# A hybrid attention layer: one x tile at a time in the front, x tiles 4 and 5 behind the key weights, query weights behind x tile 3, unit ends as reciprocal and product

## The edit

On ScalarE (and in the order of the front for all engines) steps A and B of one tile now follow each other; before, A of the next tile stood between them. SyncE gives out the loads of x tiles 4 and 5, and of those behind them, once the third of the four pieces of the key weights has landed; GpSimd gives out the load of the query weights once x tile 3 has landed. In attention a unit's end on VectorE is a reciprocal of the sums and one product into one of three buffers, without the gate; for compressed units with importances the product also covers these, and the separate `imp` step goes away. GpSimd multiplies by the gate and adds. The gates' sigmoid is finished on ScalarE by a logarithm and a second exponential (before, VectorE added one and each unit multiplied the sums by the result ahead of the reciprocal). Compressed units use two PSUM banks instead of three by turns. Some small buffers move.

```diff
-    order += [('A', 0), ('B', 0), ('A', 1), ('B', 1), ('A', 2)]
+    order += [('A', 0), ('B', 0), ('A', 1), ('B', 1)]
     for i in range(16):
-        if i + 3 < 16:
-            order.append(('A', i + 3))
+
         if i + 2 < 16:
-            order.append(('B', i + 2))
+            order += [('A', i + 2), ('B', i + 2)]
...
-        wb, cb = o_bank(at_, len(wl) + 1), o_bank(at_ + 1, 3)
+        wb, cb = o_bank(at_, len(wl) + 1), o_bank(at_ + 1, 2)
         ct = unit([([(0, 0, 512)], [])], 'cmp', 65 if tg < 2 else 97, cb, g=g, hl=hl, tg=tg)
         wt = unit(wl, 'win', 65, wb, g=g, hl=hl, tg=tg)
         tiles.extend(wt[:1] + ct + wt[1:])
-        if tg >= 2:
-            wt[2]['post'].append(('imp', ct[0]['u']))
...
+        NTMP = 3
+        tmpos = [cv.alloc([4, 97], F32) for _ in range(NTMP)]
...
-            act.activation(out=ga, in_=ga, func=AF.Exp, scale=-1.0).then_inc(gate_exp, 1)
+
+            act.activation(out=ga, in_=ga, func=AF.Exp, scale=-1.0)
             step.inc(act.activation(out=spx.rearrange('p (h i) -> p i h', h=8), in_=gates[:, :, 24:32], func=AF.Exp, scale=-1.0))
             step.wait_ge()
             act.activation(out=spx, in_=spx, func=AF.Ln, bias=1.0).then_inc(decay_set, 1)
+            step.inc(act.activation(out=ga, in_=ga, func=AF.Ln, bias=1.0))
+            step.wait_ge()
+            act.activation(out=ga, in_=ga, func=AF.Exp, scale=-1.0).then_inc(gate_set, 1)
 
...
-            w.wait_ge(gate_exp, 1)
-            dve.tensor_scalar(out=ga, in0=ga, scalar1=1.0, scalar2=None, op0=ALU.add).then_inc(gate_set, 1)
-
             n_post = 0
 
-            def reciprocal_of_sums(ob):
-                r = rec[n_post % 2]
-                step.inc(dve.reciprocal(out=r, in_=Obv[ob][:, :, 64]))
+            def unit_end(u):
+
+                ob, tg = u['bank'], u['tg']
+                r, den = rec[n_post % 2], Obv[ob][:, :, 64]
+                w.wait_ge(valued, u['end'])
+                if u['kind'] == 'cmp' and tg == 0:
+                    step.inc(dve.tensor_scalar(out=r, in0=den, scalar1=1e-30, scalar2=None, op0=ALU.max))
+                    step.wait_ge()
+                    step.inc(dve.reciprocal(out=r, in_=r))
+                else:
+                    step.inc(dve.reciprocal(out=r, in_=den))
+                if u['kind'] == 'fox':
+                    nv, c = 64, 512 + (2 * u['p'] + u['a']) * 64
+                    to = otm[:, 4 * tg:4 * tg + 4, c:c + 64]
+                else:
+
+                    nv = 97 if u['kind'] == 'cmp' and tg >= 2 else 64
+                    to = tmpos[add_no[u['u']] % NTMP][:, :, 0:nv]
+                    w.wait_ge(added, add_no[u['u']] - NTMP)
                 step.wait_ge()
-                return r
-
-            def unit_end(u):
-                ob, tg = u['bank'], u['tg']
-                w.wait_ge(valued, u['end'])
-                if u['kind'] == 'fox':
-                    r = reciprocal_of_sums(ob)
-                    c = 512 + (2 * u['p'] + u['a']) * 64
-                    dve.tensor_tensor(out=otm[:, 4 * tg:4 * tg + 4, c:c + 64], in0=Obv[ob][:, :, 0:64], in1=r.unsqueeze(2).to_broadcast([128, 4, 64]), op=ALU.mult).then_inc(unit_out, 1)
-                    return
-                c = u['g'] * 4 + u['hl']
-                fs = fsc[n_post % 2]
-                ginv = gates[:, 4 * tg:4 * tg + 4, {'cmp': 0, 'sel': 8, 'win': 16}[u['kind']] + c]
-                den = Obv[ob][:, :, 64]
-                w.wait_ge(gate_set, 1)
-                if u['kind'] == 'cmp' and tg == 0:
-                    step.inc(dve.scalar_tensor_tensor(out=fs, in0=den, scalar=1e-30, in1=ginv, op0=ALU.max, op1=ALU.mult))
-                else:
-                    step.inc(dve.tensor_tensor(out=fs, in0=den, in1=ginv, op=ALU.mult))
-                step.wait_ge()
-                step.inc(dve.reciprocal(out=fs, in_=fs))
-                step.wait_ge()
-                if u['kind'] == 'cmp':
-                    to = otm[:, 4 * tg:4 * tg + 4, c * 64:(c + 1) * 64]
-                else:
-
-                    to = tmpos[add_no[u['u']] % 2]
-                    w.wait_ge(added, add_no[u['u']] - 2)
-                dve.tensor_tensor(out=to, in0=Obv[ob][:, :, 0:64], in1=fs.unsqueeze(2).to_broadcast([128, 4, 64]), op=ALU.mult).then_inc(unit_out, 1)
-
-            def importance(u):
-                ob, tg, g = u['bank'], u['tg'], u['g']
-                w.wait_ge(valued, u['end'])
-                r = reciprocal_of_sums(ob)
-                if u['hl'] == 0:
-                    to = impacc[:, 4 * tg - 8:4 * tg - 4, g, :]
-                else:
-                    to = tmpi[imp_add_no[u['u']] % 2]
-                    w.wait_ge(imp_added, imp_add_no[u['u']] - 2)
-                dve.tensor_tensor(out=to, in0=Obv[ob][:, :, 65:97], in1=r.unsqueeze(2).to_broadcast([128, 4, 32]), op=ALU.mult).then_inc(imp_out, 1)
+                dve.tensor_tensor(out=to, in0=Obv[ob][:, :, 0:nv], in1=r.unsqueeze(2).to_broadcast([128, 4, nv]), op=ALU.mult).then_inc(unit_out, 1)
...
             load('KV')
+
+            w.wait_ge(x_in[3], 16)
             load('QN')
...
+                    g, tg, tmp = u['g'], u['tg'], tmpos[add_no[a[0]] % NTMP]
+                    c = g * 4 + u['hl']
+                    gate = gates[:, 4 * tg:4 * tg + 4, {'cmp': 0, 'sel': 8, 'win': 16}[u['kind']] + c].unsqueeze(2).to_broadcast([128, 4, 64])
+                    dst = otm[:, 4 * tg:4 * tg + 4, c * 64:(c + 1) * 64]
+                    w.wait_ge(gate_set, 1)
                     w.wait_ge(unit_out, unit_no[a[0]])
-                    pool.tensor_tensor(out=dst, in0=dst, in1=tmpos[add_no[a[0]] % 2], op=ALU.add).then_inc(added, 1)
-                elif kind == 'imp' and a[0] in imp_add_no:
-                    u = units[a[0]]
-                    dst = impacc[:, 4 * u['tg'] - 8:4 * u['tg'] - 4, u['g'], :]
-                    w.wait_ge(imp_out, imp_no[a[0]])
-                    pool.tensor_tensor(out=dst, in0=dst, in1=tmpi[imp_add_no[a[0]] % 2], op=ALU.add).then_inc(imp_added, 1)
+                    if u['kind'] == 'cmp':
+                        if tg >= 2:
+                            imp = impacc[:, 4 * tg - 8:4 * tg - 4, g, :]
+                            if u['hl'] == 0:
+                                step.inc(pool.tensor_copy(out=imp, in_=tmp[:, :, 65:97]))
+                            else:
+                                step.inc(pool.tensor_tensor(out=imp, in0=imp, in1=tmp[:, :, 65:97], op=ALU.add))
+                        pool.tensor_tensor(out=dst, in0=tmp[:, :, 0:64], in1=gate, op=ALU.mult).then_inc(added, 1)
+                    else:
+                        step.inc(pool.tensor_tensor(out=tmp[:, :, 0:64], in0=tmp[:, :, 0:64], in1=gate, op=ALU.mult))
+                        step.wait_ge()
+                        pool.tensor_tensor(out=dst, in0=dst, in1=tmp[:, :, 0:64], op=ALU.add).then_inc(added, 1)
                 elif kind == 'prep':
                     g = a[0]
                     w.wait_ge(topk_in, 16)
                     w.wait_ge(sel_set, 2 * g)
-                    w.wait_ge(imp_added, 6 * (g + 1))
+                    step.wait_ge()
...
             sp.dma_start(out=prm[:, :], in_=prm_d).then_inc(prm_in, 16)
             for i in range(1, NXS):
+                if i == 4:
+
+                    w.wait_ge(kv_in[2], 16)
                 x_tile(i)
```

More of the change, by code:

```diff
@@ L545, in build_program @@
     lead_banks = [gr['bank'] for gr in agroups if gr['kind'][0] == 'mg']
-    unit_no, imp_no, add_no, cut_no, imp_add_no = {}, {}, {}, {}, {}
+    unit_no, add_no, cut_no = {}, {}, {}
     for kind, *a in steps:
@@ L552, in build_program @@
             unit_no[a[0]] = len(unit_no) + 1
-            if u['kind'] in ('win', 'sel'):
+            if u['kind'] != 'fox':
                 add_no[a[0]] = len(add_no) + 1
[L555 to L558, removed]
         elif kind == 'exp' and tiles[a[0]]['cuts']:
@@ L595, in build_program @@
         last_turned, merge_mm, tail_mm = sem('last_turned'), sem('merge_mm'), sem('tail_mm')
-        xn_set, front_by_act, gelu_exp, gate_exp, decay_set, exped = (sem(n) for n in ('xn_set', 'front_by_act', 'gelu_exp', 'gate_exp', 'decay_set', 'exped'))
+        xn_set, front_by_act, gelu_exp, gate_set, decay_set, exped = (sem(n) for n in ('xn_set', 'front_by_act', 'gelu_exp', 'gate_set', 'decay_set', 'exped'))
         sig_set, squared, rstd_set, relu_set, act_step = (sem(n) for n in ('sig_set', 'squared', 'rstd_set', 'relu_set', 'act_step'))
-        sums_zero, small_set, u_set, front_by_dve, gelu_sum, gelu_set, vc_one, gate_set = (sem(n) for n in (
-            'sums_zero', 'small_set', 'u_set', 'front_by_dve', 'gelu_sum', 'gelu_set', 'vc_one', 'gate_set'))
-        cut_set, unit_out, imp_out, sel_set, taken, split_set, last_ot = (sem(n) for n in ('cut_set', 'unit_out', 'imp_out', 'sel_set', 'taken', 'split_set', 'last_ot'))
+        sums_zero, small_set, u_set, front_by_dve, gelu_sum, gelu_set, vc_one = (sem(n) for n in (
```

(37 more changed lines are left out.)

## The program it belongs to

```python
u = rms_norm(h, norm_mix[i])
parts = jnp.split(u @ w_in[i], IN_OFFSETS, axis=-1)      # queries, six keys/values, gates, FoX q/k/v, forget logits
gates = jax.nn.sigmoid(gate_n)                           # three branches x 8 heads
...
# sparse attention (8 heads, 2 key groups): compressed blocks, selected blocks, window of 512
o_cmp = softmax(q @ kcmp - slope * dist_c) @ vcmp
imp = jnp.einsum('bgtn,nj->bgtj', p_cmp summed over the heads of the group, overlap)
sel_idx = lax.top_k(score(imp), 16)                      # 16 blocks of 64 keys per query and group
o_n = gates[0] * o_cmp + gates[1] * o_sel + gates[2] * o_win
# forgetting attention (8 heads), with decays from log_sigmoid
o_f = forgetting_attention(q_f, k_f, v_f, f_logit)
y = g_a * (o_n @ w_branch_nsa[i]) + g_b * (o_f @ w_branch_fox[i])
h = h + y @ w_out[i]
v = rms_norm(h, norm_mlp[i])
h = h + jnp.square(jax.nn.relu(v @ w_up[i])) @ w_down[i]
return rms_norm(h, norm_final)
```

## Baseline

| What | us |
|---|---|
| Median of the runs | 1161.89 |
| The profiled execution's own time | 1160.84 |
| Its span on the slowest core (core 7) | 1159.3 |
| Spans of the 8 cores | 1155.2 to 1159.3 |
| TensorE busy in the span | 1116.2 (96%) |
| ScalarE busy | 607.6 (52%) |
| VectorE busy | 616.6 (53%) |
| GpSimd busy | 73.0 (6%) |
| TensorE waiting for ScalarE's scaled tile before a transpose (first 50 us, the first 9.3 us included) | 24.0 |
| TensorE idle before the products with the values, 93 to 560 us | 2.9 |
| TensorE busy from 93 to 400 us (a stretch of 307.0 us) | 300.4 |
| ScalarE busy from 93 to 400 us | 284.3 |

### One profiled run, no edit

The page is one execution under the profiler, slowest core; times in us unless marked ns, Lnnn a source line. Parts: engine busy times, 40 slices in busy tenths (PEclk is TensorE's granted clock), DMA queues, the critical chain, the costliest instruction groups (busy, mean ns, idle before and its releaser), DMA issues.

```text
span 1159.3 us, 25383 instructions; the slowest of 8 cores (1155.2 to 1159.3 us)
## 1 busy us (share of the span) xinstructions
PE 1116.2 (96%) x8607; PEld 602.4 (52%) x8607; DVE 616.6 (53%) x1392; ACT 607.6 (52%) x1250; POOL 73.0 (6%) x136
## 2 busy tenths in 40 slices
PE   2899999999999999999999999999999999999997
PEld 2455666675766667644444444444444444444443
DVE  2564667555534335543433477465647474747477
ACT  4756998998999999922222355312120203030354
POOL 1000232222110000000000000000000000000000
PEclk9999999999999999999999999999999999999999
DMA  9963011121121045081121234821111111111034
GB/s 198 218 147 62 21 28 29 27 41 27 27 57 24 16 75 97 2 291 37 27 47 37 55 73 100 137 38 37 37 37 37 37 37 37 37 37 37 1 127 164
DMA packets 42523, 75.28 MB, mean 65 GB/s; under 512 B 22592, under 2 KB 28480, under 8 KB 38432
## 3 DMA queue, kind: packets, MB, share of 16 engines
q0 software_dynamic: 5184, 34.15, 16.6%
q1 hardware_dynamic: 37216, 39.52, 11.8%
HBM read 89.38 MB, written 8.39 MB: 84 GB/s over the span
## 4 chain that ended last, share of the span: by engine, by line
PE 92%; DMA 3%; ACT 2%; issue 2%; DVE 2%; DVEq 0%; POOL 0%; ACTq 0%; POOLq 0%; SPq 0%
PE bank L822 60%; PE bank L975 13%; PE bank L1019 9%; PE bank L995 7%; DMA RG<-x 3%; PE bank L978 1%; PE bank L1056 1%; ACT RG L1185 0%; ACT RG L1138 0%; PE bank L869 0%; PE bank L832 0%; DVE RG L1441 0%; ACT RG L1147 0%; DVE RG L1322 0%; ACT RG L1174 0%
## 5 line engine op out<-in xcount | busy, mean ns | idle before, releaser
L822 PE MATMUL bank<-uT,arena 128*128 128x512 bf16 x1712 | 377.5, 379 | 0.5 <-DVE uT L1253 0.5
L1185 ACT ACTIVATE RG<-bank 128x512 bf16<-128x512 f32 (+1 forms) x752 | 366.2, 605 | 19.8 <-PE bank L975 10.8
L822 PE MATMUL bank<-arena,RG 128*128 128x512 bf16 x1280 | 277.6, 379 | 0.0
L822 PEld LDWEIGHTS bank<-uT,arena 128*128 128x128 bf16 x1712 | 167.3, 98 | 200.3 <-issue 0.8
L975 PE MATMUL bank<-RG 100*128 100x512 bf16 (+6 forms) x816 | 245.8, 337 | 1.9 <-ACT RG L1185 0.8
L1220 ACT ACTIVATE RG<-bank 128x512 f32<-128x512 f32 x128 | 76.3, 597 | 306.2 <-PE bank L822 301.9
L995 PEld LDWEIGHTS bank<-RG 128*128 128x128 bf16 x2864 | 169.9, 97 | 82.9 <-issue 6.5
L995 PE MATMUL bank<-RG 128*128 128x65 bf16 (+1 forms) x2864 | 209.1, 194 | 2.9 <-DVE RG L1390 1.5
L822 PEld LDWEIGHTS bank<-arena,RG 128*128 128x128 bf16 x1280 | 125.1, 98 | 151.1
L1423 DVE TENSOR_TENSOR RG<-RG,bank 128x512 f32<-128x512 f32 x256 | 174.7, 687 | 47.4 <-PE bank L822 46.8
L1461 DVE TENSOR_TENSOR RG<-RG 128x512 bf16<-128x512 f32 x128 | 88.5, 692 | 131.8 <-ACT RG L1220 131.8
(11 more groups left out here) (115 smaller groups left out, 626.1 us busy)
## 6 DMA issues: line engine op xcount, KB each, us to landing
arena<-wall POOLq DMA_DIRECT2D x30, 1024.0 KB, 9.4
RG<-x SPq DMA_DIRECT2D x32, 512.0 KB, 14.0
out<-RG SPq DMA_DIRECT2D x32, 256.0 KB, 2.3
RG<-RG SPq DMA_DIRECT2D x32, 64.0 KB, 2.0
RG<-identf SPq DMA_DIRECT2D x32, 64.0 KB, 2.0
RG<-c_qx SPq DMA_DIRECT2D x8, 144.0 KB
arena<-wall POOLq DMA_DIRECT2D x4, 256.0 KB, 17.0
RG<-wall POOLq DMA_DIRECT2D x1, 1024.0 KB, 12.3
```

What stands on the lines that cost most here:

```text
L822: i = pe.matmul(out=banks[bank][:, 0:cols], lhsT=lhsT(k), rhs=rhs(k), start=k == 0, stop=k == n - 1)
L1185: act.activation(out=PT[t % NPT][:, 0:d['cols']], in_=banks[t % 4][:, 0:d['cols']], func=AF.Exp).then_inc(exped, 1)
```

## Expected

TensorE was taken to bound most of the span, with ScalarE's order and x's landing deciding before about 50 us. Minus 4.3, minus 0.5, plus 1 gave about 3.8 us less: 1158.1 us, range 1154.5 to 1161.6.

## On the chip

Run time stayed within half a per cent, up by 0.34%.

The changed kernel takes 1166.53 us in the median against 1162.05 us for the kernel before: the ratio is 1.0034, with a 95% interval of 1.0022 to 1.0046. It is slower by about 4 us. (Some executions ran slow at a lower granted clock; the ratios and the medians from here on, 1165.99 us for the changed kernel, are of the others, and the landmarks leave out two cores of one run, at a clock of 0.97 where the others had 0.99.)

What follows compares the result with a forecast made beforehand.

Steps and rivals of the forecast that it cites:

- Finishing one tile at a time: Front, ScalarE: tiles no longer wait for the next one's transfer; TensorE reaches tile 8 4 to 5 us earlier, minus 4.3.
- Holding x tiles 4 and 5 back: Front, x loads: moves bytes, saves none; x tile 4 near 26 us, 5 near 29.5, 6 near 33.
- the busy DMA engines (a share of 1.04): Front, transfers up to 36 us: DMA share 1.04 and 1.01, given as reason that holding tiles back saves no bytes.
- After tile 8 the rest of the front follows: Front behind tile 8: no step written for it; the sum counts minus 4.3 us for the front and no loss there.
- The other side: Idle transfers and late query weights leave the front no gain, GpSimd's longer unit ends delay top-k: 1163.5 us; slower 0.08.
- Attention costs 0.5 us net: Attention: about 1 us lost to added gate passes on ScalarE, against about 0.5 us gained by shorter unit ends.
- two gate passes: ScalarE before attention's first exponential: two more passes over the gates, 0.51 us each, about 1 us lost.
- shorter unit ends: Attention: TensorE's idle time is small (2.9 us before the value products), so they are worth about 0.5 us.
- GpSimd's second product: Attention, GpSimd: claimed to be off the path; no term in the sum.

## Review

### Why the prediction was wrong

The prediction was 1158.1 us (1154.5 to 1161.6), 3.8 us faster; measured were 1166.53 us, a ratio of 1.0034, about 4 us slower. The main cause is that x came late in two places of the front, each of which by itself took away the whole gain: the loads of x tiles 4 and 5 held back until key weights had landed, and the load of x tile 15, which the new order put behind the constants on SyncE's queue. With the holds taken out and tile 15's load put ahead, and all else as changed, the kernel took 1158.88 us, 2.5 us less than the kernel before beside it. With the holds alone it took 1164.45 us (3.1 more), with the late tile 15 alone 1165.31 us (3.9 more, as much as with both). What the kernel with neither lacks of the forecast 3.8 us is mostly the net cost of attention, 1.5 us instead of 0.5.

- **Finishing one tile at a time lets TensorE reach tile 8 some 4 to 5 us earlier, worth 4.3 us.** The mechanism was right, and its size nearly. Without the two late loads tile 8 was transposed at 45.8 us instead of 49.2, 3.4 us earlier, and the last tile 3.5 us earlier. Against a kernel with the old front and the same unit ends (1162.89 us) this front saved 4.0 us.
- **Holding x tiles 4 and 5 back moves bytes and saves none; tile 4 near 26 us, tile 5 near 29.5, tile 6 near 33.** This step failed. In the mean of the cores ScalarE began tile 4 at 31.1 us, tile 5 at 35.3 and tile 6 at 39.2. The forecast took the busy DMA engines (a share of 1.04) for a sign that they would stay busy whatever the order. They did not. From 22 to 24 us one core moved 7 GB/s, where the kernel before moved 201: both queues had run empty, and the next transfer of x took 4.5 us on this core from its issue to its first packet (3.0 in the mean of the cores). Then the two queues took turns by packets, not bytes: 45 packets of x to 55 of weights, of 4 and 8 KB, so that x got 20.2% of the engines' time. The Trainium skill states this rule ("DMA: Bandwidth & Descriptors", section on queues, rings and completion order): an engine round-robins between the queues it has work for, at the granularity of packets. The counts of the trace agree: in the kernel before, the two queues of one core moved 111 and 107 packets from 22 to 26 us.
- **After tile 8 the rest of the front follows.** This was not argued at all, a loss there was put at nothing, and it failed too. Tile 15 came 29.7 us after tile 8 instead of 27.6. One order list serves all engines, and moving the sums back one round moved the load of the last tile from ahead of the constants to behind them: in the mean of the cores it was given out at 63.1 us instead of 52.1. With the holds taken out tile 8 came at 45.6 us, but tile 15 still at 78.1.
- **The other side: idle transfers and late query weights, so that the front gains nothing, and GpSimd's longer unit ends delay the top-k work, 1163.5 us.** The idle transfers were one of the two causes, but named as the unlikely case and with too small a price. For weights TensorE waited on no core in the first 100 us. The top-k work (the choice of blocks) was indeed delayed: TensorE waited 2.38 us for it instead of 1.01. This does not show in the time by itself, since other waits became shorter.
- **Attention costs 0.5 us net: 1 us for two gate passes, less 0.5 us for shorter unit ends; GpSimd's second product is off the path.** With the old front and attention alone changed the kernel took 1162.89 us, 1.5 us more than before (ratio 1.0012, 1.0003 to 1.0022). The passes did delay the first exponential by 1.02 us after the first product of the compressed keys, on every core. The shorter unit ends paid more than was forecast: TensorE's waits from the first exponential to the merge fell from 8.5 to 6.8 us in the mean of the cores, though GpSimd's longer work, which was not off the path, lengthened the one wait for the top-k work. What was missing in the sum is TensorE's clock: at the start of attention it fell to its lower level on seven cores of eight in that kernel and on none with the two passes left out. In the changed kernel it fell on four there and on seven after the wait for the top-k work; the mean granted clock up to the merge was 0.994 instead of 0.998, so that the stretch took 386.8 us as before (386.7). With the old front and without the two passes it took 384.8 us, and the kernel 0.9996 of the time before (0.998 to 1.0012).

### What to carry to other kernels

Where one list orders the work of several engines, look up what moves on each of them: a step put one round later on ScalarE also moved a load behind a dozen microseconds of issues of constants on the queue of SyncE. Before holding a transfer back, ask what else that queue has to do meanwhile and which packets it will then meet; a queue that ran empty was not refilled at once here (up to 4.5 us from issue to first packet), and packets of 4 KB lost against packets of 8 KB (20.2% of the engines' time to 84.3%). When two waits lie one behind the other, test them in a square: either one taken out alone looked like a failed theory here (0.0 and 0.9 us off the changed kernel), both together gave 6.4 us. And a stretch that is as long as before may hide changes that cancel: look at its waits and its clock as well.

### What was not expected of the hardware

A transfer given out at 21.97 us on one core had its first packets only after 26 us, with the engines almost still from 22 to 24 us (0.9 to 4.5 us over the eight cores). And TensorE lost more than it waited: in the kernel with the late tile 15 but without the holds, a stretch of 6 us after a wait of 4.73 us ran at a granted clock of 0.62, where it was 1.00 on the same core of the kernel without that wait. Much shorter waits were followed by a fall too: after 2.38 us of waiting for the top-k work the clock was lower for a while on seven of the eight cores of the changed kernel, and after 1.01 us there on none before the change. With attention alone changed the wait was as long (2.35 to 2.37 us) and the clock fell there on one core only, so the length of a wait does not decide it alone. The Trainium skill ("TensorE: Matmul & The Clock Gate", section on the HAM clock gate) describes a matmul engine that falls to 1.2 GHz when it idles and climbs back to 2.4 GHz under load; the stretch at 0.62 agrees.
